# Mixer of a hybrid encoder step: five tensors turned by whole 128x128 transpositions instead of 64x64 products, evicted in quarters, and another head order of the outputs

## The edit

The five tensors are turned by four transpositions of whole 128x128 blocks each (one for each pair, both chunks and both heads at once) instead of sixteen 64x64 products. In PSUM the rows are then chunks and the columns heads, while the tiles in SBUF want the rows to be heads. So each of the five evictions becomes four: 64 partitions x 256 elements each, for each chunk and each head of a pair, and two of the four write to the other half of the partitions than they read. In the RWKV outputs the three products of each head are no longer issued head by head but by pairs: one product for both heads, then the next product for both.

```diff
+        def turned(bank, k, hh):
+
+            return ps[k * L:(k + 1) * L, bank, :].rearrange("p (q h v) -> p q h v", q=PAIRS, h=2)[:, :, hh, :]
...
+            def rows_of(x, bank, name):
+                for k in range(NCH):
+                    for hh in range(2):
+                        last = act.activation(x[hrows[hh], k, :, :], turned(bank, k, hh), ACT.Copy)
+                last.then_inc(*a_s.did(name))
...
-                    b(v_tok[r].rearrange("p c q v -> p (c q v)"), ps[r, 3, 0:NCH * 256], ACT.Copy, f"v_tok{r.start}")
-                    b(k_key[r].rearrange("p c q v -> p (c q v)"), ps[r, 5, 0:NCH * 256], ACT.Copy, f"k_key{r.start}")
+                    rows_of(v_tok, 3, f"v_tok{r.start}")
+                    rows_of(k_key, 5, f"k_key{r.start}")
...
-                    b(hk_key[r].rearrange("p c q v -> p (c q v)"), ps[r, 4, 0:NCH * 256], ACT.Copy, f"hk_key{r.start}")
-                    b(hv_tok[r].rearrange("p c q v -> p (c q v)"), ps[r, 5, 0:NCH * 256], ACT.Copy, f"hv_tok{r.start}")
+                    rows_of(hk_key, 4, f"hk_key{r.start}")
+                    rows_of(hv_tok, 5, f"hv_tok{r.start}")
...
+            def turn(bank, x):
+                for q in range(PAIRS):
+                    last = pe.transpose(ps[:, bank, q * TT:(q + 1) * TT], x[:, q, :], ident[:, :])
+                return last
...
-                by_head(3, chan(rv[j]), eye, HEAD)
-                by_head(4, chan(bneg[j]), eye, HEAD)
-                by_head(5, chan(khat[j]), eye, HEAD).then_inc(*pe_s.did("keys"))
+                turn(3, rv[j])
+                turn(4, bneg[j])
+                turn(5, khat[j]).then_inc(*pe_s.did("keys"))
...
-                by_head(4, chan(hk2[j]), eye, HEAD)
-                by_head(5, chan(hv[j]), eye, HEAD).then_inc(*pe_s.did("h_keys"))
+                turn(4, hk2[j])
+                turn(5, hv[j]).then_inc(*pe_s.did("h_keys"))
...
-                    for h in heads:
-                        hh, q = h % 2, h // 2
-                        o = chunk(ps[halves[hh], 2, q * TT:(q + 1) * TT], k)
-                        mm(o, now[halves[hh], q, :], chunk(kr[j][halves[hh], q, 1, :], k), True, False)
-                        mm(o, sa[k][hrows[hh], q, :], mt_pt[hrows[hh], k, q, L:2 * L], False, False)
-                        last = mm(o, v_tok[hrows[hh], k, q, :], nt_qt[hrows[hh], k, q, L:2 * L], False, True)
+                    o = lambda hh, q: chunk(ps[halves[hh], 2, q * TT:(q + 1) * TT], k)
+                    for q in range(heads.start // 2, heads.stop // 2):
+                        for hh in range(2):
+                            mm(o(hh, q), now[halves[hh], q, :], chunk(kr[j][halves[hh], q, 1, :], k), True, False)
+                        for hh in range(2):
+                            mm(o(hh, q), sa[k][hrows[hh], q, :], mt_pt[hrows[hh], k, q, L:2 * L], False, False)
+                        for hh in range(2):
+                            last = mm(o(hh, q), v_tok[hrows[hh], k, q, :], nt_qt[hrows[hh], k, q, L:2 * L], False, True)
...
+            def rows_of(x, bank, name):
+                for k in range(NCH):
+                    for hh in range(2):
+                        last = vec.tensor_copy(x[hrows[hh], k, :, :], turned(bank, k, hh))
+                last.then_inc(*v_s.did(name))
...
-                    bcopy(b_key[r].rearrange("p c q v -> p (c q v)"), ps[r, 4, 0:NCH * 256], f"b_key{r.start}")
+                    rows_of(b_key, 4, f"b_key{r.start}")
```

More of the change, by code:

```diff
@@ L1531, in valid @@
             return slice(0, TT if more else TS)
+        assert NCH == 2 and TT == P and L == HEAD and len(rows) == 1
         block = ctx.enter_context(nc.Block())
@@ L1968, in chan @@
                 return lambda hh, q, k: chunk(x[halves[hh], q, :], k)
+            def turn(bank, x):
+                for q in range(PAIRS):
+                    last = pe.transpose(ps[:, bank, q * TT:(q + 1) * TT], x[:, q, :], ident[:, :])
+                return last
             def toks(x):
                 return lambda hh, q, k: x[hrows[hh], k, q, :]
-            def eye(hh, q, k):
-                return ident[halves[hh], halves[hh]]
             def scores(bank, left, j):
```

## The computation

```python
# RWKV-7, per token (kk: unit key, a: gate, w: decay)
def step(S, inp):
    r_t, w_t, k_t, v_t, kk_t, a_t = inp
    sa = jnp.einsum('bhvk,bhk->bhv', S, -kk_t)
    S = S * w_t[:, :, None, :] + sa[..., None] * (kk_t * a_t)[:, :, None, :] + v_t[..., None] * k_t[:, :, None, :]
    return S, jnp.einsum('bhvk,bhk->bhv', S, r_t)

# HGRN2, per chunk
def step(S, inp):
    qc, lfc, kc, vc = inp
    b = jnp.cumsum(lfc, axis=1)
    o = jnp.einsum('blhk,bhkv->blhv', qc * jnp.exp(b), S)
    ...
    o = o + jnp.einsum('btsh,bshv->bthv', att, vc)
    S = S * jnp.exp(bl)[..., None] + jnp.einsum('bshk,bshv->bhkv', kc * jnp.exp(bl[:, None] - b), vc)
    return S, o
```

## Baseline

| what | value |
|---|---|
| time, median of 3 runs | 3278.24 us (3275.75 to 3278.87) |
| profiled execution: own time / span | 3278.53 us / 3276.8 us |
| mean granted TensorE clock (share of full) | 0.977 |
| PE busy | 3045.2 us (93%), 31012 instructions |
| PEld (weight loads) busy | 2669.1 us (81%) |
| DVE busy | 1650.7 us (50%) |
| ACT busy | 930.3 us (28%) |
| POOL busy | 325.5 us (10%) |

### Its profile

One profiled execution on the slowest core, in us unless ns is written; L12 is line 12 of the kernel. 1 busy time (PEld: TensorE's weight loads), 2 busy tenths in 40 slices (PEclk: granted clock), 3 DMA queues, 4 the chain that ended last, 5 costly groups with the idle time before them and its releaser, 6 DMA issues. The chain is left out here.

```text
span 3276.8 us, 72012 instructions
## 1 busy us (share of the span) xinstructions
PE 3045.2 (93%) x31012; PEld 2669.1 (81%) x31012; DVE 1650.7 (50%) x2521; ACT 930.3 (28%) x1779; POOL 325.5 (10%) x332
## 2 busy tenths in 40 slices
PE   5999999999999999795898999999889999789998
PEld 4999999989999999554777888878777888578876
DVE  7576544566424444233666666666555322344443
ACT  3477533452212222001232323232223111211111
POOL 5000000000000000201232322323210000000000
PEclk9999999999999999897999999999999999899999
DMA  5011222331265222534233433342243433432221
GB/s 122 28 43 43 86 87 80 111 117 61 69 66 104 95 99 93 198 150 114 70 99 82 109 84 107 78 110 80 67 128 111 128 115 109 185 122 71 103 87 46
DMA packets 394545, 315.85 MB, mean 96 GB/s; under 512 B 88016, under 2 KB 362704, under 8 KB 393264
## 3 DMA queue, kind: packets, MB, share of 16 engines
q1 hardware_dynamic: 372000, 303.25, 31.6%
q0 software_dynamic: 2304, 8.39, 0.6%
q10 hardware_dynamic: 19984, 0.35, 0.4%
HBM read 191.78 MB, written 120.15 MB: 95 GB/s over the span
## 5 line engine op out<-in xcount | busy, mean ns | idle before, releaser
L1116 PE MATMUL in_ps<-in_hT_high,in_w_high 128*128 128x420 f32 x2080 | 752.6, 362 | 7.6 <-POOL in_hT_low L501 7.6
L1116 PE MATMUL in_ps<-in_hT_high,in_w_low 128*128 128x420 f32 x2080 | 736.2, 354 | 0.0
L1116 PE MATMUL in_ps<-in_hT_low,in_w_high 128*128 128x420 f32 x2080 | 736.0, 354 | 0.0
L1116 PEld LDWEIGHTS in_ps<-in_hT_high,in_w_high 128*128 128x128 f32 x2080 | 392.9, 189 | 33.2 <-issue 21.6
L1116 PEld LDWEIGHTS in_ps<-in_hT_low,in_w_high 128*128 128x128 f32 x2080 | 392.2, 189 | 13.0 <-issue 6.4
L1116 PEld LDWEIGHTS in_ps<-in_hT_high,in_w_low 128*128 128x128 f32 x2080 | 392.5, 189 | 7.3
L2879 PE MATMUL mixo_ps<-mixo_w_high,mixo_y_high 128*128 128x512 f32 x512 | 160.4, 395 | 2.3 <-DVE mixo_w_low L2848 2.3
L2879 PE MATMUL mixo_ps<-mixo_w_low,mixo_y_high 128*128 128x512 f32 x512 | 161.7, 396 | 0.0
L2879 PE MATMUL mixo_ps<-mixo_w_high,mixo_y_low 128*128 128x512 f32 x512 | 160.7, 395 | 0.0
L1765 ACT ACTIVATE mixp_tu_inv<-mixp_ps 128x512 f32<-128x512 f32 (+1 forms) x170 | 94.3, 555 | 203.8 <-PE mixp_ps L1867 202.6
L830 DVE SCALAR_TENSOR_TENSOR in_outs<-in_th,in_ps 128x416 f32<-128x416 f32 x100 | 58.2, 585 | 175.8 <-ACT in_th L557 175.8
(11 more groups left out here) (491 smaller groups left out, 5758.8 us busy)
## 6 DMA issues: line engine op xcount, KB each, us to landing
pc<-in_outs SPq DMA_DIRECT2D x270, 208.0 KB, 2.0
in_w_tile<-in_w_in_dram SPq DMA_DIRECT2D x52, 512.0 KB, 3.9
mixp_rw_in<-pc SPq DMA_DIRECT2D x16, 1024.0 KB, 5.9
mixo_y_in<-yt SPq DMA_DIRECT2D x16, 1024.0 KB, 6.2
mixp_hg_in<-pc SPq DMA_DIRECT2D x16, 768.0 KB, 4.6
pc<-in_full SPq DMA_DIRECT2D x8, 1040.0 KB, 6.2
in_x_in<-in_x_prompt_dram SPq DMA_DIRECT2D x16, 512.0 KB, 3.8
mixp_kr<-pc SPq DMA_DIRECT2D x32, 256.0 KB, 2.9
```

The source lines that it names most:

```text
L1116: last = pe.matmul(o, left(a, k), right(b, k), start=p is passes[0], stop=p is passes[-1])
```

## Forecast, written ahead of the run

TensorE was taken as busy almost throughout the mixer, savings counting only where PE, not VectorE, comes last: 1.2 - 0.5 + 0.2 = 0.9 us a tile at best, 0.8 taken, times 17, about 13 us: 3265 us, 3247 to 3279 eight times in ten.

## Timing with the edit

Run time went down by 0.58%.

The changed kernel takes 3257.03 us (3254.56 to 3260.89, 4 runs) where the kernel before took 3276.99 us beside it: ratio 0.9942, 95% interval 0.9924 to 0.9959, 20 us faster.

The account below looks back on a forecast made before the run.

Parts of the forecast that it names:

- The keys' saving: Mixer tile, turning v and two keys: 2.97 us to about 1.3, 1.7 us saved, but lost to PE waiting longer for VectorE's qi.
- HGRN's saving: Mixer tile, turning HGRN's two tensors: 2.03 us to about 0.85, 1.2 us saved before a product without wait, where PE is last.
- the longer `b_key`: VectorE's eviction copy grows by about 0.9 us, delaying the bonus product and HGRN's attention products by some 0.5 us a tile.
- The output order: New RWKV output order mostly shortens work before a wait for VectorE; only a tile's last outputs may give about 0.2 us.

## Looking back

### Why the time was forecast right and the reason was not

- **The time.** 3265 us were forecast, 3247 to 3279 us as the range, faster by over 0.2% at 0.66. Measured were 3257.03 us against 3276.99 us, ratio 0.9942 (0.9924 to 0.9959). That the time fell in the range was luck: the forecast added up time on TensorE's path, and most of the gain came from something that it did not contain.
- **The main cause.** TensorE waits less for its own instructions. In the mixer it stood idle with no other engine to wait for during 23.1 us before and 10.3 us after; each such wait falls where one fetched block of 256 instructions ends, and 40 of the 41 end 2.2 to 2.9 us after a transfer of instructions has begun. A mixer tile without these waits takes 52.1 us before and after, and still the 16 tiles fell from 875.4 to 857.1 us. With 128 instructions added once ahead of the first tile, which moves all block ends by half a block, the kernel before took 3278.16 us and the changed one 3255.36 us, with 25.3 and 7.2 us of such waits: the gain does not hang on one placement.
- **The keys' saving is lost: right.** The forecast was that PE would only wait longer for VectorE behind the shorter turning of v and the two keys. The turning fell by 1.44 us (1.7 forecast), and PE's wait for VectorE behind it grew from 0.33 to 1.52 us. Only in the first tile, where VectorE has no previous tile to finish, is it kept: between the two kernels with moved block ends that tile fell from 52.53 to 50.18 us, HGRN's part included.
- **HGRN's saving less the longer `b_key` is 0.7 us a tile: this step failed.** The forecast set 1.2 us saved on HGRN's tensors against 0.5 us that the longer `b_key` copy on VectorE would delay PE. The turning saves 0.94 us. With HGRN's tensors alone turned this way, the undisturbed tile fell to 51.4 us, so it counts, by 0.7 us. But `b_key` grew from 0.67 to 1.72 us (by 1.05 us; 0.9 forecast) and the bonus product behind it came 1.2 us later; PE waits 0.61 us for it where it waited for nothing. The level 8 product starts 13.43 us into the tile instead of 13.35 us: the two terms cancel.
- **The output order gives 0.2 us: right in size.** Alone it measured 0.9987 of before (0.9975 to 1.0) and an undisturbed tile of 51.97 us, against 52.14 us.
- **What the sum left out.** It took the one tile that was read, 52.2 us long, for all. The tiles before ran from 52.1 to 56.8 us, the last to 64.1 us, and that spread was in the profile: 23.1 us of idle "issue" time in the middle of equal products. The forecast of 13 us from path time and the measured 20 us, most of it from code waits, agree only in sign and rough size.
- **Why the waits became rarer: in part shown.** PE ran through 36 of the 159 blocks of the mixer in under 4.3 us before, and through 2 of 142 after; at the ends of these quick blocks lie 9.5 of the 12.8 us of waits that are gone. With the block ends moved it is the same: 35 and 1 quick blocks, and 13.3 of 18.1 us. No run took the quick blocks away by themselves, and their number is not the whole: with v and the keys alone turned whole, 22 were left, and the waits at them stayed at 10.4 us. Nor does the count of instructions alone do it: with 168 instructions fewer a tile ahead of a wait for VectorE, 20.9 us of waits were left, and with 144 more in idle time 0.2 us, in the fastest kernel (3246.23 us).
- **What stays open.** When a fetch begins. A block's transfer began later than 2.5 us after PE's step into the block ahead of it 36 times in 159 before, 29 in 142 after, and 4 in 152 in the kernel with 144 instructions more; why, no run shows. Loads in front of the fetch are at most a small part: with the mixer's data cut from 83.3 to 34.8 MB the waits were 22.4 us and the time 0.9987 of before (0.9977 to 0.9996). When the fastest kernel's block ends were moved by half a block, 6.8 us of waits came back, but 5.9 of them behind the 16 tiles, and PE's wait behind late data loads (6.2 us) was the larger part of what the tiles grew by.

### What to carry to other kernels

Compare the lengths of equal tiles before adding up a path: where they differ, find the idle time without a releaser in the middle of equal instructions, and look at the instruction queue there. On an engine that runs long unrolled code, a change of instructions anywhere moves the block ends everywhere behind it, so a gain of half a per cent should be tried at a second placement before it is put down to the change. A shorter PE step counts only if the copies that pay for it are not on the path: turning HGRN's tensors alone took 3250.77 us (0.9917 of before, 0.9897 to 0.9936) and turning all five 3257.03 us (0.9942, 0.9924 to 0.9959), so the other three at least won nothing more.

### What the runs showed of the hardware

- TensorE's code is fetched during the run: 161 transfers, 2.64 MB, in the mixer of the kernel before, 144 in that of the changed one. The Trainium skill, "Trainium Architecture — The Big Picture", section "The software stack", says that the instruction streams are moved into each engine's memory when the program is loaded; these traces show that this is not all, for transfers go on through the whole execution. The Trainium skill, "Perfetto Trace Analysis", section "The 4-stage abstract model", gives an instruction 64 bytes; the traces agree, with 65 bytes for each record taken away.
- A copy of 64 partitions x 256 elements out of PSUM takes as long when it changes the half of the partitions as when it does not (median 417 and 427 ns against 404 and 428 ns on VectorE), and as long as one of 128 partitions x 256 (0.42 us). So four of them take 1.72 us on VectorE and 1.55 us on ScalarE, against 0.67 and 0.60 us for one copy of 128 x 512 with the same data. The Trainium skill, "Perfetto Trace Analysis", section "Optimizing Scalar/DVE Operations", says that each such instruction has an overhead of data access, so that grouping into larger ones can help an engine that is saturated; the traces agree on the overhead, for half the elements (256 instead of 512) take 0.43 of 0.67 us.
- Four transpositions of 128x128 turn what sixteen 64x64 products turn, in 0.5 us against 1.0 us of PE time (1.53 us for three tensors against 2.97 us).
- TensorE can need its next block of code sooner than it comes: in the kernel before it ran through the quickest blocks of 256 instructions in about 3.5 us, and 29 of 159 block ends were waited for.
